# The second layer's modulation computed wholly inside the first feed-forward, and one gate placed ahead of the last spectral products

## What was changed

The four TensorE products for the second layer's first 16 rows go from the start, with their eight weight jobs. The DVE rows of the first feed-forward now cover all 48 rows, 24 pairs: pairs 0 to 9 in products 1 to 10 of the first up half, pairs 10 to 17 in products 0 to 7 of the second up half, and two pairs in each of its products 8, 9 and 10. The second load of such a product is issued after ScalarE's copy of the hidden block. In the x0 stage DVE takes the first convolution and the gates of block 1 around the sixth spectral product, and GpSimd the low part of the following weights ahead of its two parts.

```diff
     ada0 = [("ada", 0, n) for n in range(24)]
-    ada1 = [("ada", 1, n) for n in range(24)]
-    stage("ada_a", ada0[:8] + ada1[:8])
+    stage("ada_a", ada0[:8])
...
+def row_pairs(half, r):
+
+    if half == 0:
+        return (r - 1,) if r else ()
+    return (10 + r,) if r < 8 else (2 * r + 2, 2 * r + 3)
...
                 ins.then_inc(mlp_mm, 1)
-                fill()
+                if layer < 2:
+                    fill()
...
-                    if t == 5 or c and t == 1:
+                    if t == 5 and c == 0:
                         fill()
...
-                    if n in (3, 5):
+                    if n == 3:
                         fill()
...
+                    def rows_in(pairs):
+
+                        for n in pairs:
+                            act.wait_ge(mod_done, n + 1)
+                            act.dma_start(MW, A["modw"][:, 2 * n:2 * n + 2, :]).then_inc(mod_in, 16)
+
                     def rows(r):
...
-                        n = r - 1 + half * FH
-                        if n < 16:
-                            act.wait_ge(mod_done, n + 1)
-                            act.dma_start(MW, A["modw"][:, 2 * n:2 * n + 2, :]).then_inc(mod_in, 16)
+                        rows_in(row_pairs(half, r)[:1])
...
                         run(at_row(HIDH, r)[:, lo:hi], T[:, 1, lo:hi], ACT.Copy).then_inc(hid_hi, 1)
-                        if layer == 0 and half == 0 and isinstance(r, int) and r == 0:
+                        if layer == 0:
+                            rows_in(row_pairs(half, r)[1:])
+                        if layer == 0 and half == 0 and r == 0:
...
             x0_conv(0, 0)
             spectrum_products(4, US[0])
             x0_conv(0, 1)
+            x0_conv(1, 0)
+            gate(0)
             spectrum_products(5, US[1])
-            for n in range(1, 4):
+            x0_conv(1, 1)
+            gate(1)
+            for n in range(2, 4):
                 x0_conv(n, 0)
                 gate(2 * n - 2)
                 x0_conv(n, 1)
...
-                n = r - 1 + half * FH
-                if n >= 16:
-                    return
-                dve.wait_ge(mod_in, 16 * (n + 1))
-                for q in range(2):
-                    m = 16 + 2 * n + q
-                    for j in range(2):
...
+                for n in row_pairs(half, r):
+                    dve.wait_ge(mod_in, 16 * (n + 1))
+                    for q in range(2):
+                        m = 2 * n + q
+                        for j in range(2):
...
+                    ins.then_inc(mod_done, 1)
+                if half and r == FH - 1:
+                    dve.wait_ge(mod_done, 25)
...
             spectrum_parts(4, False)
+            low(following([x0 + 1]), 0, (0,))
             spectrum_parts(5, True)
-            low(following([x0 + 1]), 0, (0,))
             spectrum_parts(5, False)
```

More of the change, by code:

```diff
@@ L106 @@
 PLAN = plan()
-PAIR = {g: n for n, g in enumerate([g for g, job in enumerate(JOBS) if job[0] == "ada"][::2])}
+PAIR = {g: n if n < 4 else n + 4
+        for n, g in enumerate([g for g, job in enumerate(JOBS) if job[0] == "ada"][::2])}
+LAST_AT = (3, 7)
+def row_pairs(half, r):
+    if half == 0:
+        return (r - 1,) if r else ()
+    return (10 + r,) if r < 8 else (2 * r + 2, 2 * r + 3)
 G0 = AT["out0"]
@@ L598, in ada @@
                                      W[:, s, 8 * b + 4 * k:8 * b + 4 * k + 4, :].rearrange("p a c -> p (a c)"),
-                                     start=part == 0 and at == 0, stop=part == 1 and at == 7)
+                                     start=part == 0 and at == 0, stop=part == 1 and at == LAST_AT[group])
                         ins.then_inc(blocks_done, 1)
@@ L1310, in _ @@
                 if c:
-                    copy_row(0, AT["ada_a"] + 14)
+                    copy_row(0, AT["ada_a"] + 6)
                 for m in range(6):
@@ L1757, in _ @@
                         dve.wait_ge(flipped, 1)
-                        mods(0, 0, 16)
-                        mods(1, 0, 16).then_inc(mods_a, 1)
+                        mods(0, 0, 16).then_inc(mods_a, 1)
                         dve.wait_ge(mods_a, 1)
@@ L1915, in _ @@
             gains(1, 0, 4, "n2").then_inc(pair_free[2], 1)
-            gains(2, 1, 1, "n1")
             for n in range(6):
@@ L2092, in mod_rows @@
                     return
-                n = r - 1 + half * FH
-                if n >= 16:
-                    return
-                dve.wait_ge(mod_in, 16 * (n + 1))
-                for q in range(2):
-                    m = 16 + 2 * n + q
-                    for j in range(2):
[L2100 to L2104, removed]
+                for n in row_pairs(half, r):
[3 more added lines that the diff above has]
+                        for j in range(2):
+                            ins = dve.tensor_tensor_reduce(MW[:, q, :] if j else WASTE, MW[:, q, :], SPREAD[:, j, :], 1.0,
+                                                           vec("ada_b", 48 + m), ALU.mult, ALU.add, MOD[:, 1, m, j:j + 1])
+                            if q == j == 0:
+                                ch.link(ins)
+                    ins.then_inc(mod_done, 1)
+                if half and r == FH - 1:
+                    dve.wait_ge(mod_done, 25)
             def feed_forward(layer, n, segs):
@@ L2132, in _ @@
             feed_forward(0, 1, SEGS)
-            dve.wait_ge(mod_done, 17)
+            dve.wait_ge(mod_done, 25)
+            gains(2, 1, 1, "n1")
             gains(3, 1, 4, "n2")
@@ L2596, in _layout @@
         "wall": wall.reshape(len(JOBS), P, JT * P), "vec": vec,
-        "modw": a["ada_w"][1][:, 16 * P:].T.reshape(32, P, D).transpose(1, 0, 2),
+        "modw": a["ada_w"][1].T.reshape(48, P, D).transpose(1, 0, 2),
         "xT": xt.reshape(KT, P, TOK).transpose(1, 0, 2), "w_dt": wdt.reshape(KT, P, 32).transpose(1, 0, 2),
```

## The program it belongs to

```python
for layer in range(2):
    mod_l = split(silu(c) @ ada_w[layer] + ada_b[layer], 6)
    mod_c = split(silu(c_ctx) @ ada_w[layer] + ada_b[layer], 6)
    h = rmsnorm(x, norm1_g[layer]) * (1 + mod[1]) + mod[0]
    o = ssd_hyena_mixer(h) if layer == 0 else attn_mixer(h)
    x = x + mod[2] * o
    h = rmsnorm(x, norm2_g[layer]) * (1 + mod[4]) + mod[3]
    x = x + mod[5] * (silu(h @ w_gate) * (h @ w_up)) @ w_out
return rmsnorm(x, final_g)

def hyena_op(hp):
    x0, x1, v = split(conv3(hp), 3)
    u = x1 * v
    return x0 * (irfft(rfft(u) * rfft(filter)) + bias * u)
```

## The kernel as it stood

| | |
|---|---|
| time, median of 3 runs | 2204.93 us (2204.57 to 2212.95) |
| the profiled execution, time and span | 2205.47 us, 2203.6 us |
| TensorE busy | 2094.3 us (95%) |
| DVE busy | 939.0 us (43%) |
| GpSimd busy | 815.7 us (37%) |
| chain of waits, shares | TensorE 86%, DVE 5%, GpSimd 4%, DMA 2% |
| load of a pair of modulation rows, 1 MB, issue to landing | 6.5 us (median of 16) |
| GpSimd low part of a weight block | 2.2 us (mean) |

### One profiled run, no edit

How to read it: one execution, slowest core, us unless ns; L and a number is a source line. 1 busy time by engine, 2 the same in 40 slices (tenths; PEclk the granted TensorE clock), 3 DMA queues, 4 the chain that set the end, 5 groups by cost and what they waited for, 6 DMA issues and landing times.

```text
span 2203.6 us, 29482 instructions
## 1 busy us (share of the span) xinstructions
PE 2094.3 (95%) x11738; PEld 1676.1 (76%) x11738; DVE 939.0 (43%) x1373; ACT 442.6 (20%) x831; POOL 815.7 (37%) x438
## 2 busy tenths in 40 slices
PE   7999999999988999999999999997989999999997
PEld 2477668888876778888888888886766677888886
DVE  4543545203347763335441353233446663322334
ACT  3331110012434550040100001103026602100110
POOL 1443646122247764242322323234210135444442
PEclk9999999999989999999999999999989999999999
DMA  9444321111110012123332232122200022223222
GB/s 391 160 148 149 117 94 48 39 58 48 39 37 2 1 60 87 58 67 115 139 105 70 96 115 83 46 72 78 67 29 1 1 76 82 85 86 110 95 76 77
DMA packets 50681, 182.31 MB, mean 83 GB/s; under 512 B 5329, under 2 KB 5841, under 8 KB 49425
## 3 DMA queue, kind: packets, MB, share of 16 engines
q1 hardware_dynamic: 45136, 156.32, 21.0%
q10 hardware_dynamic: 4928, 21.57, 2.6%
q0 software_dynamic: 512, 2.95, 0.4%
HBM read 178.72 MB, written 2.10 MB: 82 GB/s over the span
## 4 chain that ended last, share of the span: by engine, by line
PE 86%; DVE 5%; POOL 4%; DMA 2%; issue 2%; ACT 1%; SPq 0%; ACTq 0%; DVEq 0%; POOLq 0%
PE psum L530 21%; PE psum L535 21%; PE psum L531 21%; PE psum L1161 2%; PE psum L1149 2%; DMA weights<-in_wall 2%; PE psum L1178 2%; PE psum L717 1%; POOL weights_lo L2255 1%; PE psum L753 1%; PE psum L680 1%; PE psum L929 1%; PE psum L597 1%; PE psum L954 1%; DVE normed L1952 1%
## 5 line engine op out<-in xcount | busy, mean ns | idle before, releaser
L2255 POOL TENSOR_TENSOR weights_lo<-weights,weights_hi 128x1024 fp32r<-128x1024 f32 (+1 forms) x224 | 496.6, 2218 | 977.7 <-DVE weights_hi L1704 977.7
L535 PE MATMUL psum<-normed_lo,weights_hi 128*128 128x512 f32 x1760 | 505.5, 350 | 0.0
L1704 DVE CAST weights_hi<-weights 128x1024 fp32r<-128x1024 f32 (+1 forms) x228 | 162.5, 713 | 782.0 <-PE psum L535 707.3
L530 PE MATMUL psum<-normed_hi,weights_hi 128*128 128x512 f32 x1088 | 392.1, 360 | 7.4 <-DVE weights_lo L1800 4.6
L531 PE MATMUL psum<-normed_hi,weights_lo 128*128 128x512 f32 x1088 | 371.6, 356 | 0.0
L535 PEld LDWEIGHTS psum<-normed_lo,weights_hi 128*128 128x128 f32 x1760 | 282.3, 188 | 16.5
L530 PEld LDWEIGHTS psum<-normed_hi,weights_hi 128*128 128x128 f32 x1088 | 204.7, 188 | 57.9 <-DVE weights_lo L1800 4.3
L530 PE MATMUL psum<-normed_first_hi,weights_hi 128*128 128x512 f32 (+1 forms) x672 | 230.8, 343 | 4.9 <-DVE weights_lo L1800 2.6
L531 PEld LDWEIGHTS psum<-normed_hi,weights_lo 128*128 128x128 f32 x1088 | 205.1, 188 | 34.1 <-issue 1.0
L531 PE MATMUL psum<-normed_first_hi,weights_lo 128*128 128x512 f32 (+1 forms) x672 | 212.0, 337 | 0.0
L530 PE MATMUL psum<-hidden_hi,weights_hi 128*128 128x512 f32 (+1 forms) x528 | 189.0, 358 | 0.0
(11 more groups left out here) (331 smaller groups left out, 3067.9 us busy)
## 6 DMA issues: line engine op xcount, KB each, us to landing
weights<-in_wall SPq DMA_DIRECT2D x232, 512.0 KB, 3.9
phase<-in_modw ACTq DMA_DIRECT2D x16, 1024.0 KB, 6.5
weights<-in_wall SPq DMA_DIRECT2D x32, 384.0 KB, 3.2
weights<-in_wall SPq DMA_DIRECT2D x32, 320.0 KB, 3.1
residual<-in_xT SPq DMA_DIRECT2D x1, 3072.0 KB, 16.4
phase<-in_tab ACTq DMA_DIRECT2D x2, 1280.0 KB, 5.5
residual<-in_xT ACTq DMA_DIRECT2D x1, 1920.0 KB, 7.2
normed<-in_window SPq DMA_DIRECT2D x1, 1536.0 KB, 13.5
```

What stands on the lines that cost most here:

```text
L530: mm(acc[:, lo:hi], WH[:, b, k, :], high[:, lo:hi], start=st, stop=False)
L535: ins = mm(acc[:, lo:hi], WH[:, b, k, :], low[:, lo:hi], start=False, stop=en)
L1704: dve.tensor_copy(high_home(gs[0])[:, b, 0:n, :], W[:, s, HALF * b:HALF * b + n, :]).then_inc(w_hi, 1)
L2255: TT(WL[:, s, at, :], W[:, s, at, :], high_home(gs[0])[:, b, 0:width(gs[0], b), :].bitcast(f32), ALU.subtract).then_inc(w_lo, 1)
```

## Forecast, written ahead of the run

TensorE was taken to bound the kernel, at 95% of the span, with DVE keeping it waiting. Sum: 2204.9 - 6 - 5 + 25 + 4, about 2222 us, 8 times in 10 between 2210 and 2231.

## Measured

The edit cost 0.71% of the run time.

The changed kernel took 2223.65 us (median of 5 runs, 2221.41 to 2227.66) against 2207.19 us for the kernel before (5 runs, 2204.57 to 2212.95): ratio 1.0071, interval 1.0057 to 1.0085, so it is slower by 16.5 us. Its profiled execution has a span of 2219.6 us against 2203.6 us, 16.0 us more, and TensorE is busy 2089.3 us against 2094.3 us. TensorE's idle time therefore grew by 21.0 us: the added time is not added work on TensorE.

What follows compares the result with a forecast made beforehand.

Steps and rivals of the forecast that it cites:

- Stalls of 7, 7 and 11 us, 25 in sum: Second up half, last three products: load 6.5 plus DVE 5.0 us against 4.9 spare stalls TensorE, 25 us in all.
- The middle stall: Second up half: the stall of some 7 us forecast behind the second of the three products with two pairs.
- Lower clock behind the stalls, 4 us: After the three idles behind the doubled products, TensorE's clock costs perhaps 4 us.
- The gate ahead of the last products, 5 us gained: x0 stage: TensorE's 4.3 us wait for the first gate goes, plus a little clock behind it; 5 us gained.
- The lighter start, 6 us gained: Start: four modulation products go, three on the chain of waits (8.2 us); DVE paces the filter's second half, so 6 counted.

## Review

### Why the prediction was right, and where its terms were off

The kernel before took 2207.2 us, the changed one 2223.65 us; 2222 us was forecast, and for the reason that the runs bear out: the last three products of the second up half (products 8, 9 and 10) carry two pairs of modulation rows each through a buffer that holds one, so DVE comes late to its cast of the next weights and TensorE waits. This is the main cause of the outcome. With one pair in each of those products, the other three pairs left out, the kernel took 2199.49 us, 24.2 us less than the changed kernel. With the double work kept and only the second load left out it took 2207.57 us, 16.1 us less. So 16.1 of the 24.2 us are the wait for a load that could not start before the first pair was done, and 8.1 us are DVE's work on the second pair.

Term by term:

- *Stalls of 7, 7 and 11 us, 25 in sum.* The forecast set a second load of 6.5 us and a second pair of 5.0 us against the 4.9 us that such a product leaves spare, and more behind the third, where the shorter down product follows. TensorE's trace shows 7.31, 1.33 and 12.15 us, 20.8 in sum. The first and the third are near to what was worked out. The spare time was near too: without the second load, 5.0 us of added work left 0.55 us of idle behind the first doubled product. The middle stall was mis-sized. The sum took 6.5 us for every load, the median of the profile's page, but the two loads on which this stall hung took 4.83 us each. The product to be covered ran longer itself, 1397.17 to 1416.05 or 18.9 us instead of 16.75, because it followed an idle stretch, at a granted clock of 0.84 in its first 13 us. And DVE was early in that turn: after its late cast it went on while TensorE still waited for the low part, so its first pair began 1.5 us behind the product's start (1398.70), where it began 4.0 us behind in the turn before (1377.17 after 1373.14). Here a stall lengthened the product behind it by 2.1 us, and gave the late engine that time to catch up.
- *Lower clock behind the stalls, 4 us.* It was about 4.5 us (25.3 lost, 20.8 of them idle). On this the Trainium skill, page "TensorE: Matmul & The Clock Gate", section "What's actually happening", says that the low clock of 1.2 GHz is the default and that activity releases it. The traces agree as far as they go: in the changed kernel's start the granted clock was 0.50 from 28 to 32 us, behind an idle stretch of 5.9 us, and 1.00 from 34 us, TensorE working again since 28.9 us.
- *The gate ahead of the last products, 5 us gained.* The x0 stage became 6.1 us shorter (125.6 to 119.5 us), and 119.4 us with that part of the change alone: the wait of 4.3 us is gone, and with it the lower clock behind it (0.89 from 364 to 380 us before, 1.00 after). With that part alone the whole kernel's median fell by 3.6 us, interval of the ratio 0.9969 to 0.9995.
- *The lighter start, 6 us gained.* The reasoning of this term failed at one step; what the term is worth stays uncertain. The step was to take three products off the chain of waits (4.05, 2.35 and 1.85 us) as if what follows kept its length. The second and third did give their 4.2 us: in the changed kernel 24 filter products and what lay between them went from 14.9 to 10.6 us. The first gave nothing. What followed it, the first 24 filter products, was waiting for the filter's small network as well, so it began 1.4 us earlier, not 4; and TensorE, now idle for 5.9 us before, ran it at half clock at first: 12.42 us instead of 10.58, so that it ended 0.4 us later. With eight products that nobody reads put in ahead, so that TensorE was busy up to them, they took 10.65 us. The second gain is not steady: with the same start the second 24 took 10.62 us in two executions and 12.32 us in another, and why stays open. In single executions the gain is hard to see. The spectra's last product began at 320.3 and 326.0 us in two profiles with the old start, and at 319.6, 320.6 and 323.8 us in three with the new one. Between whole times, the kernel with one pair in each of the last products (2199.49 us, 5 runs) lies 4.2 us under the one with the gate's part alone (2203.67 us, 10 runs), and the start is the main difference between the two; their runs overlap (2194.93 to 2200.90, 2198.06 to 2207.40), so this too is a rough figure.

That 2222 us came so close is in part luck. In the two profiled executions the gains were 7.4 us ahead of the doubled products, not 11; the stalls 20.8 us, not 25; the clock behind them 4.5 us, not 4; and 1.9 us came back at the head of the attention by the clock, which had not been foreseen. An overestimate of the gains and an overestimate of the middle stall nearly cancelled.

### What to carry to other kernels

When work is moved to an engine with idle time, ask what it does within one turn (here one product of TensorE), not how busy it is on average. DVE was busy 43% of the span, and one pair per turn fitted with 4.9 us to spare, but a second one came with a load of 5 to 7 us in series, because the buffer was single and the instructions behind it had to wait in order. Count the reload and the work together against the spare time of that turn, and put doubled turns where the turn behind is not shorter: ahead of the shorter down product the stall was 12.15 us, ahead of a full one 7.31 us. Taking filling work off a busy engine gives back less than its length where the engine then idles ahead of the next products and runs them at the lower clock: a modulation product of 4.05 us taken out of the start here gave back nothing, since the products behind it began 1.4 us earlier and took 1.8 us more.

### What the runs showed of the hardware that was not expected

- The same 1 MB load took 4.83 us where only its own queue moved data, 4.83 us again beside 0.25 MB of weight loads, and 6.4 and 6.8 us where 0.39 and 0.72 MB of weight loads moved in the same 7 and 8 us. The Trainium skill, page "DMA: Bandwidth & Descriptors", section "Bandwidth", has 6.15 us for a 1 MB load issued from GpSimd, as busy time of the DMA engines. Issued from ScalarE's queue and alone, the load here took less from issue to landing, and for this kernel the measurement decides.
- With 3.09 us of idle ahead of them the filter's first 24 products began at the lower clock (0.50 from 30 to 32 us) and took 12.35 us; with 0.32 us they took 10.65 us (one execution each). The idle stretch alone does not settle it: behind the same idle of 2.3 us the second 24 took 10.62 us in two executions and 12.32 us in a third, at granted clocks of 1.00 and 0.86. In the kernel before, the modulation product in front of the first 24 ran at a granted clock of 0.56 to 0.59 from 26 to 30 us, and the filter's products behind it at 1.00: the clock had risen under the product that the change removed.

The two windows of the kernel before (columns as in the windows above):

```profile
28.00:30.00 2.00, 2.00 (x10) 0.19 (x4) 0.16 (x3) 0.84 (x1) 0.00 (x0) 0.56 0.99 417
30.00:32.00 2.00, 2.00 (x6) 0.87 (x5) 0.00 (x0) 0.00 (x0) 0.00 (x0) 1.00 0.96 378
```
